# Expert v rows gathered by 32 slots of 4 tokens and summed on four column groups of TensorE, eight half-steps behind the u rows

**Profile.** One profiled execution on the slowest core, in us unless ns is written; L12 is line 12 of the kernel. 1 busy time (PEld: TensorE's weight loads), 2 busy tenths in 40 slices (PEclk: granted clock), 3 DMA queues, 4 the chain that ended last, 5 costly groups with the idle time before them and its releaser, 6 DMA issues.

```text
span 2165.5 us, 19961 instructions
## 1 busy us (share of the span) xinstructions
PE 1668.6 (77%) x6372; PEld 990.3 (46%) x6372; DVE 1590.8 (73%) x3271; ACT 477.9 (22%) x1102; POOL 1258.5 (58%) x1129
## 2 busy tenths in 40 slices
PE   7999988994879864958787979698686774594545
PEld 6544656691434432336555656576434242131211
DVE  3532772297888985876799999978697887569775
ACT  1221333122524510211111121121161340111010
POOL 0000000006777787677678877877777777467775
PEclk9999967996989977979989999899898896797777
DMA  4211773237999999999999999999999999999997
GB/s 143 79 74 67 50 273 117 101 118 280 377 408 369 369 333 404 378 403 395 404 410 369 357 395 409 349 410 410 408 403 409 409 407 415 408 380 409 352 373 271
DMA packets 203512, 698.12 MB, mean 322 GB/s; under 512 B 37712, under 2 KB 51728, under 8 KB 194896
## 3 DMA queue, kind: packets, MB, share of 16 engines
q0 software_dynamic: 161504, 604.58, 72.1%
q1 hardware_dynamic: 41904, 92.27, 13.0%
HBM read 690.38 MB, written 10.55 MB: 324 GB/s over the span
## 4 chain that ended last, share of the span: by engine, by line
POOL 33%; PE 22%; DVE 19%; DMA 12%; issue 11%; SPq 1%; ACT 1%; DVEq 0%; POOLq 0%; ACTq 0%
POOL arena L792 17%; POOL arena L804 15%; PE bank L826 13%; DMA arena<-in_uv,arena 11%; PE bank L2152 8%; DVE arena L2053 4%; DVE arena L2071 2%; DVE arena L1793 2%; DVE arena L1790 2%; POOL arena L771 1%; PE bank L838 1%; DVE arena L1795 1%; DMA arena<-in_kwin 1%; SPq L2127 1%; DVE arena L1845 1%
## 5 line engine op out<-in xcount | busy, mean ns | idle before, releaser
L826 PE MATMUL bank<-arena 128*128 128x254 f32 (+15 forms) x4570 | 1306.3, 447 | 429.3 <-DMA arena<-in_uv,arena 289.1
L826 PEld LDWEIGHTS bank<-arena 128*128 128x128 f32 (+5 forms) x4570 | 745.3, 192 | 952.1 <-issue 663.8
L792 POOL DMA_INDIRECT arena<-in_uv,arena x544 | 616.9, 1134 | 371.5 <-DVE arena L1861 174.0
L2053 DVE CUSTOM_DVE_ANT_0 arena<-arena 128x1024 f32<-128x1024 f32 x544 | 649.2, 1225 | 237.8 <-DMA arena<-in_uv,arena 230.4
L804 POOL DMA_INDIRECT arena<-in_uv,arena x544 | 602.1, 1107 | 187.7 <-issue 155.8
L2071 DVE SCALAR_TENSOR_TENSOR arena<-arena 128x1024 f32<-128x1024 f32 x274 | 352.0, 1285 | 34.6 <-DMA arena<-in_uv,arena 25.1
L1657 ACT ACTIVATE arena<-arena 128x128 f32<-128x128 f32 (+1 forms) x265 | 90.9, 388 | 845.3 <-DVE arena L2063 845.1
L2152 PE MATMUL bank<-arena 128*128 128x272 f32 (+7 forms) x960 | 254.5, 454 | 19.0 <-DMA arena<-in_xT 8.0
L2152 PEld LDWEIGHTS bank<-arena 128*128 128x128 f32 (+2 forms) x960 | 151.1, 185 | 118.7 <-issue 86.2
L757 POOL DMA_DIRECT2D arena<-out_p_kc x2 | 1.4, 687 | 317.9 <-DMA out_s_C<-arena 317.9
L1361 ACT ACTIVATE arena<-bank 128x512 f32<-128x512 f32 (+6 forms) x230 | 110.7, 518 | 199.4 <-PE bank L838 162.5
(11 more groups left out here) (245 smaller groups left out, 756.9 us busy)
## 6 DMA issues: line engine op xcount, KB each, us to landing
arena<-in_w_pq SPq DMA_DIRECT2D x10, 2048.0 KB, 10.5
arena<-in_uv,arena POOLq DMA_INDIRECT x1088, 8.3
arena<-in_w_out SPq DMA_DIRECT2D x6, 2048.0 KB, 11.6
arena<-in_w_in SPq DMA_DIRECT2D x5, 2048.0 KB, 7.3
arena<-in_w SPq DMA_DIRECT2D x4, 2048.0 KB, 12.2
arena<-in_w_pq SPq DMA_DIRECT2D x8, 1024.0 KB, 18.4
arena<-in_subk SPq DMA_DIRECT2D x3, 1024.0 KB, 9.1
arena<-in_xT SPq DMA_DIRECT2D x2, 1088.0 KB, 7.8
```

The lines of the kernel that those rows point to most:

```text
L792: nc.gpsimd.indirect_dma_start(uv[buf(h, r)][:, 0:D], None, half_rows, bass.IndirectOffsetOnAxis(eidx_u[:, t, s0 + r:s0 + r + 1], 0))\
L826: return te.matmul(out, l, r, start=start, stop=stop)
L2053: last = ve.tensor_tensor_reduce(out=uv[b][:, 0:D], in0=uv[b][:, 0:D], in1=x_sb[:, t, :], scale=1.0, scalar=0.0, op0=ALU.mult, op1=ALU.add ...
```

**Timings so far.**

| what | value |
|---|---|
| median of three runs | 2173.1 us |
| profiled execution, its span | 2165.5 us |
| TensorE matmul busy | 1668.6 us, 77% |
| VectorE busy | 1590.8 us, 73% |
| ScalarE busy | 477.9 us, 22% |
| GpSimd busy | 1258.5 us, 58% |
| DMA moved | 698.12 MB, mean 322 GB/s |
| u dots on VectorE (line 2053) | 544 of 1225 ns, 649.2 us |
| v rows added on VectorE (line 2071) | 274 of 1285 ns, 352.0 us |
| diagonals on ScalarE (line 1657) | 265 of 388 ns, 90.9 us |
| a gather, from issue to landing | 8.3 us, median |

**Reference program.**

```python
def peer_ffn(x, w_pq, sub_keys, u_tab, v_tab):
    ...
        fs, fpos = lax.top_k(cand.reshape(PEER_BLOCK, PEER_HEADS, -1), PEER_TOPK)
        eidx = jnp.take_along_axis(cidx.reshape(PEER_BLOCK, PEER_HEADS, -1), fpos, axis=-1)
        g = jax.nn.softmax(fs, axis=-1)
        u = u_tab[eidx]
        v = v_tab[eidx]
        a = jax.nn.gelu(jnp.einsum('pd,phkd->phk', xb, u).astype(jnp.float32), approximate=False)
        return jnp.einsum('phk,phkd->pd', (g * a).astype(v.dtype), v)

def block_tail(x, mix, w_out, ln_g, ln_b, w_pq, sub_keys, u_tab, v_tab):
    h = layer_norm(ALPHA * x + mix @ w_out, ln_g[0], ln_b[0])
    return layer_norm(ALPHA * h + peer_ffn(h, w_pq, sub_keys, u_tab, v_tab), ln_g[1], ln_b[1])
```

**Change tried.** The u rows are fetched and used as before. A v gather now brings, for 4 tokens, the rows of 32 slots: a partition is a slot, and the indices come from a transpose of the index tile. A half-step of v covers 16 tokens (four column groups of 4) and 32 slots. Its four gathers are multiplied by four 32-column slices of a mostly zero weight matrix, each into its own 32 rows of the output banks; no v row is added on VectorE. Gelu, weights and their transpose are done once in eight half-steps, ScalarE copies them into the matrix (two of them, zeroed once by GpSimd, one again for the sample tile), and v stands eight half-steps behind u. The residual is added through a matmul with a scaled identity whose columns are permuted, ScalarE copies the sum out, and the output is written in pieces of 8 rows. GpSimd asks for the v rows of a half-step first, then for the u rows.

```diff
-        def rows_on_vector(h):
...
-        FSUM = [4 * h - VSUM[h] for h in range(N_HALL + 1)]
+        LAG_V = 8
+        N_STEP = N_HALL + LAG_V + 1
+        N_Q = N_HALL // 8
+        Y_AT = [H0[t + 1] + LAG_V + 1 for t in range(PT)]
...
-            for t in range(TILES):
+            for t in range(PT):
                 sp.wait_ge(s_fin, t + 1)
-                sp.dma_start(o["y"][t * P:t * P + ROWS[t], :], x_sb[0:ROWS[t], t, :]).then_inc(s_out, 16)
+                for k in range(4):
+                    for b in range(4):
+                        row, at = t * P + 32 * b + 8 * k, 32 * k + 8 * b
+                        sp.dma_start(o["y"][row:row + 8, :], x_sb[at:at + 8, t, :]).then_inc(s_out, 16)
...
+            def load_v(g):
+
+                t = half_slots(g)[0]
+                if g >= 2:
+                    pool.wait_ge(s_free, g - 1)
+                for k in range(4):
+                    c = 32 * ((g - H0[t]) // 8) + 8 * k + g % 8
+                    nc.gpsimd.indirect_dma_start(uv[buf(g, k)][:, D:2 * D], None, half_rows,
+                                                 bass.IndirectOffsetOnAxis(vidx_u[:, t % 3, c:c + 1], 0),
+                                                 element_offset=D).then_inc(s_vr[buf(g, k)], 16)
+
+            pool.wait_ge(s_cpv, 2)
+            for z in range(2):
+                nc.gpsimd.memset(spread_w[z], 0.0).then_inc(s_sz, 1)
             pool.wait_ge(s_qf, 8)
             pool.wait_ge(s_idx, 1)
             load_u(0)
-            for h in range(N_HALL):
+            for h in range(N_STEP - 1):
                 if h == 0:
                     pool.wait_ge(s_sf, 8)
+                if h >= LAG_V:
+                    load_v(h - LAG_V)
                 if h + 1 < N_HALL:
                     if h + 1 in H0:
                         pool.wait_ge(s_idx, H0.index(h + 1) + 1)
                     load_u(h + 1)
-                load_v(h)
...
+            def add_half(g):
+
+                t, n, j = half_slots(g)[0], g // 8, g % 8
+                pe_eng.wait_ge(s_sw8, n + 1)
+                if g in H0[:PT]:
                     for c2 in range(2):
+                        mm(PB[c2][:, :], alpha_p, x_sb[:, t, c2 * 512:c2 * 512 + 512], True, False)
+                for k in range(4):
+                    pe_eng.wait_ge(s_vr[buf(g, k)], 16 * (g // 2 + 1))
+                for c2 in range(2):
+                    for k in range(4):
+                        c = 32 * (8 * k + j)
+                        last = mm(PB[c2][q32[k], :], spread_w[n % 2][:, c:c + 32],
+                                  uv[buf(g, k)][:, D + c2 * 512:D + c2 * 512 + 512],
+                                  g == H0[PT], g + 1 in H0 or g + 1 == N_HALL)
+                last.then_inc(s_free, 1)
...
+            for h in range(N_STEP):
                 for _ in range(pieces_at(h)):
                     next(todo)
-                if h in H0[1:]:
-                    pe_eng.wait_ge(s_lv, NORMS.index(("out", H0.index(h) - 1)) + 1)
-                half_rows(h)
+                if h in Y_AT:
+                    pe_eng.wait_ge(s_yc, Y_AT.index(h) + 1)
+                if h > LAG_V:
+                    add_half(h - LAG_V - 1)
...
+            def spread_weights(n):
+
+                if n < 2 or n == N_Q - 1:
+                    act.wait_ge(s_sz, 2 if n < 2 else 3)
+                act.wait_ge(s_w8, n + 1)
+                if n >= 2:
+                    act.wait_ge(s_free, 8 * (n - 1))
+                if n < N_Q - 1:
+                    for b in range(4):
+                        r = slice(32 * b, 32 * b + 32)
+                        dst = spread_w[n % 2][r, :].rearrange("p (k c) -> p k c", k=4)[:, :, 8 * b:8 * b + 232:33]
+                        last = sc.activation(dst, w_slot[r, n % 2, :].rearrange("p (k j) -> p k j", k=4), ACT.Copy)
+                else:
+                    last = sc.activation(spread_w[n % 2][:, 0:1024:33], w_slot[:, n % 2, :], ACT.Copy)
+                last.then_inc(s_sw8, 1)
...
-                link(ve.tensor_scalar(eidx_u[:, t, 0:ns], fa[:, 0, 0:ns], 2.0, None, ALU.mult))
+                ve.tensor_scalar(eidx_u[:, t % 2, 0:ns], fa[:, 0, 0:ns], 2.0, None, ALU.mult)
+                link(ve.transpose(ff[:, 0, 0:ns], fa[:, 0, 0:ns]))
+                if t >= 3:
+                    dve.wait_ge(s_free, H0[t - 2])
+                link(ve.tensor_scalar(vidx_u[:, t % 3, 0:ns], ff[:, 0, 0:ns], 2.0, None, ALU.mult))
...
+            def weigh_rows(n):
+
+                t, s0 = half_slots(8 * n)
+                dve.wait_ge(s_gl, n + 1)
+                link(ve.tensor_tensor(dots[:, n % 2, :], dots[:, n % 2, :], gw[:, t % 2, s0:s0 + 32], ALU.mult))
+                if n >= 2:
+                    dve.wait_ge(s_sw8, n - 1)
+                ve.transpose(w_slot[:, n % 2, :], dots[:, n % 2, :]).then_inc(s_w8, 1)
                 settle(s_w8)
-                for r in range(ND[h]):
...
-                        last = ve.scalar_tensor_tensor(acc_v, uv[b][:, D:2 * D], w8[:, b:b + 1], acc_v,
-                                                       ALU.mult, ALU.add)
```

More of the change, by code:

```diff
@@ L168, in program @@
         g_ln = pl.take(4 * D).rearrange("p (k d) -> p k d", k=4)
-        eidx = pl.take(TILES * SLOTS).rearrange("p (t s) -> p t s", t=TILES)
+        eidx = pl.take(2 * SLOTS).rearrange("p (t s) -> p t s", t=2)
         eidx_u = eidx.bitcast(U32)
-        gw = pl.take(TILES * SLOTS).rearrange("p (t s) -> p t s", t=TILES)
+        vidx = pl.take(3 * SLOTS).rearrange("p (t s) -> p t s", t=3)
+        vidx_u = vidx.bitcast(U32)
+        gw = pl.take(2 * SLOTS).rearrange("p (t s) -> p t s", t=2)
+        dots = pl.take(2 * 32).rearrange("p (z s) -> p z s", z=2)
+        w_slot = pl.take(2 * 32).rearrange("p (z s) -> p z s", z=2)
+        alpha_p = pl.take(128)
+        pl.take(128)
         stat = pl.take(TILES * 2 * 16)
@@ L326, in program @@
         half_at = ring_at + 8192
-        tail_at = ring_at - 8 * 128 - 24
+        tail_at = ring_at - 8 * 128
         pk = Place(mid, tail_at)
@@ L398, in program @@
         SC = [SC_0, SC_1, SC_l[:, 0], SC_l[:, 1]]
[L401 to L405, removed]
+        p6 = Place(ring_at)
         uv = [p6.take(2 * D) for _ in range(NR)]
@@ L525, in program @@
         s_w8 = sem("weights_done")
-        s_dg = sem("diagonals_done")
-        s_y = sem("experts_summed")
+        s_yc = sem("experts_sum_copied")
+        s_sz = sem("spread_weights_zeroed")
+        s_sw8 = sem("weights_spread")
         s_fin = sem("y_done")
@@ L631, in program @@
         NORMS = [("in", 0), ("in", 1)]
-        for h in range(N_HP):
+        for h in range(N_STEP):
             NORMS += [("in", t) for t, k in ((2, K_LN[2]), (3, K_LN[3]), (PT, K_NORM)) if AFTER[k] == h]
-            if h in H0[1:]:
-                NORMS.append(("out", H0.index(h) - 1))
-        NORMS += [("out", PT - 1), ("out", PT)]
+            if h in Y_AT:
+                NORMS.append(("out", Y_AT.index(h)))
+        NORMS += [("out", PT)]
         fills = [0]
@@ L792, in load_u @@
                     nc.gpsimd.indirect_dma_start(uv[buf(h, r)][:, 0:D], None, half_rows,
-                                                 bass.IndirectOffsetOnAxis(eidx_u[:, t, s0 + r:s0 + r + 1], 0))\
+                                                 bass.IndirectOffsetOnAxis(eidx_u[:, t % 2, s0 + r:s0 + r + 1], 0))\
                         .then_inc(s_ur[buf(h, r)], 16)
[L796 to L806, removed]
+            def load_v(g):
[10 more added lines that the diff above has]
+                nc.gpsimd.memset(spread_w[z], 0.0).then_inc(s_sz, 1)
             pool.wait_ge(s_qf, 8)
@@ L817, in rest_gpsimd @@
                     load_u(h + 1)
-                load_v(h)
+                if h == 8 * (N_Q - 1) + 3:
+                    pool.wait_ge(s_free, 8 * (N_Q - 2))
+                    nc.gpsimd.memset(spread_w[(N_Q - 1) % 2], 0.0).then_inc(s_sz, 1)
                 for n in issue.get(h, ()):
@@ L1320, in pieces @@
                 yield
[L1322 to L1333, removed]
-                    for c2 in range(2):
[L1335 to L1343, removed]
+            def add_half(g):
+                t, n, j = half_slots(g)[0], g // 8, g % 8
+                pe_eng.wait_ge(s_sw8, n + 1)
+                if g in H0[:PT]:
+                    for c2 in range(2):
+                        mm(PB[c2][:, :], alpha_p, x_sb[:, t, c2 * 512:c2 * 512 + 512], True, False)
+                for k in range(4):
+                    pe_eng.wait_ge(s_vr[buf(g, k)], 16 * (g // 2 + 1))
+                for c2 in range(2):
+                    for k in range(4):
+                        c = 32 * (8 * k + j)
[3 more added lines that the diff above has]
+                last.then_inc(s_free, 1)
@@ L1664, in rest_scalar @@
+            id4 = ident.rearrange("p (b k j) -> p k b j", b=4, k=4)
+            sc.activation(alpha_p.rearrange("p (k b j) -> p k b j", k=4, b=4), id4, ACT.Copy, scale=ALPHA)
+            todo = pieces()
```

(46 more changed lines are left out.)

29 lines of the change are left out of this document (9 added, 20 removed).

**Estimate beforehand.** The gather stream was taken as the bound, with only GpSimd's waits to gain: 496.5 + 73 + 127 x 11.8 + 63 + 20 = 2151 us of span, and the timed median 8 above: 2158 us, range 2090 to 2215.

**Effect.** The edit cost 6.1% of the run time.

The changed kernel takes 2306.2 us, the median of four runs (2302.1 to 2309.8), against 2171.3 us before (now the median of four runs; 2173.1 us is that of the first three): 1.061 times the time, 95% interval 1.058 to 1.065. The forecast was 2158 us, within 2090 to 2215.

The account below looks back on a forecast made before the run.

Parts of the forecast that it names:

- The stream of gathers bounds the kernel: Middle of the span: 1088 gathers keep DMA 0.99 to 1.02 busy; most of VectorE's 352 us is not on the path.
- Two thirds of GpSimd's 67.8 us of waits go: GpSimd's waits, 0.5 us per half-step: two thirds vanish, giving 11.8 us per half-step instead of 12.13 us.
- The strongest way to the other side: GpSimd's waits stay, pace stays 12.13 us, both ends cost 136 us: 2200 us; slower by over 1% got 0.29.
- The ends: Start with only u fetched, 73 us; nine half-steps of v after the last u, 63 us; last gather to end, 20 us.
- Eight matmuls of 4.1 us in series: TensorE, per half-step: eight 32-column matmuls at 0.52 us each take 4.1 us, less if the four column groups overlap.
- The new gathers: GpSimd's gather stream: the change takes no byte off it; no extra cost for the new gathers is named.

**Why the prediction was wrong: the v buffers come free a step late, and u queues behind them.**

**What happened.** The change made the kernel 6.1% slower (2306 us against 2171 us) because GpSimd, which issues all gathers in order, now waits 273 us for TensorE to free v buffers, against 30 us before, and the DMA engines run dry meanwhile. (GpSimd's whole waits for TensorE and VectorE rose by 230 us, and shorter gathers gave 97 us back: 133 us, about the loss.) Two things do this together. TensorE frees a v buffer only one step ahead of the next gather into it, behind a piece of unrelated work; and GpSimd asks for v first, so that wait also holds the u gathers, on which VectorE's dots, and behind them its share of the next pieces, depend. The loop closes on itself. Taking away either of the two gave back nearly everything: with v multiplied ahead of TensorE's pieces the kernel took 2175.6 us, with v asked for a step later 2177.9 us, with u asked for first 2188.5 us, each against 2171 to 2173 us of the kernel before. Put into the kernel before, a multiplication one step later cost 1.2%, the order v, u 2.5%, both together 12.9%.

The trace of the changed kernel shows one turn of the loop. In its timeline (start, length, engine, line, operation, count, and in brackets the idle time before and who ended it), around 800 us:

```profile
787.27 3.64 PE L834 MATMUL bank<-arena 128*32 128x512 f32 x16 [6.58 <-DMA arena<-in_uv,arena]
...
807.17 2.29 DVE L1862 TENSOR_TENSOR arena<-arena 128x2048 f32<-128x2048 f32 x1
809.50 2.29 DVE L1864 TENSOR_TENSOR arena<-arena 128x2048 f32<-128x2048 f32 x1
811.82 2.29 DVE L1865 TENSOR_REDUCE arena<-arena 128x128 f32<-128x2048 f32 x1
...
814.15 0.94 POOL L793 DMA_INDIRECT arena<-in_uv,arena  x1 [0.31 <-issue]
...
816.23 0.42 DVE L1938 TENSOR_TENSOR arena<-arena 128x248 f32<-128x248 f32 x1
...
816.70 1.92 PE L846 MATMUL bank<-arena 128*31 128x128 f32 x8 [25.79 <-DVE arena L1938]
818.55 7.32 PE L834 MATMUL bank<-arena 128*32 128x512 f32 x48
...
822.40 0.94 POOL L804 DMA_INDIRECT arena<-in_uv,arena  x1 [7.31 <-PE bank L834]
...
827.37 0.94 POOL L793 DMA_INDIRECT arena<-in_uv,arena  x1 [0.31 <-issue]
...
833.79 1.23 DVE L2077 CUSTOM_DVE_ANT_0 arena<-arena 128x1024 f32<-128x1024 f32 x1 [12.44 <-DMA arena<-in_uv,arena]
```

TensorE is done with a half-step of v at 790.9 us and then idle for 25.8 us. The next v had been asked for from 789.7 to 794.8 us; between 785 and 830 us a gather lands 5.6 us after its issue in the median, so this v was there from about 801 us (an estimate). But the next instruction in TensorE's program is a matmul of the attention, which needs VectorE's line 1938; and VectorE, in its own order, first does the dots of u, up to 807.2 us, and a piece of retrieval (lines 1862 to 1865). Only then, at 818.6 us, does TensorE come to v, and GpSimd, idle since 815.1 us, goes on at 822.4 us. The u gathers follow from 827.4 us, and VectorE, idle for 12.4 us, has its next u row at 833.8 us. The busy share of the DMA engines over these 45 us, in 40 slices of 1.1 us, shows what it costs; from 820 to 823 us they do nothing:

```profile
DMA  9999588997999989898889998699971000479999
```

The Trainium skill, page "PSUM — Partial Sum Buffer", section "Engine vs sequencer instructions", says that the queues of the other engines are strict first-in-first-out and that TensorE's matmuls start and complete in program order; the trace agrees: for some 16 of these 25.8 us a v that had landed stood behind work that wasn't ready.

**Point by point.**

- "The stream of gathers bounds the kernel, and VectorE's 352 us of v rows are mostly off the path": right. With v off VectorE it stood idle 717 us for u rows, and even with the loop repaired (v multiplied ahead of the pieces) the kernel only came back to 2176 us, at 12.03 us a half-step against 12.13 us before. The bytes moved are the same, 698 MB.
- "Two thirds of GpSimd's 67.8 us of waits go, so a half-step takes 11.8 us": this is the step that failed. A half-step took 13.00 us, and the waits rose to 298 us. I took the waits of the kernel before as a stock from which a relief can only take. But they are a result of how many steps lie between freeing a buffer and wanting it, and the diff changes just that: the wait on the half-step two before is kept in GpSimd, and TensorE's use is moved one step back. It could be counted in the diff: what GpSimd waits for in step h TensorE does in step h - 2 before, in step h - 1 after. And a smaller fault lies in the same step: with v multiplied ahead of TensorE's pieces a half-step still took 12.03 us, not 11.8 us, and GpSimd waited 162.5 us. The DMA engines were busy 1.00 to 1.03 in most stretches then, so fewer waits on GpSimd had little to give.
- The strongest way to the other side named the right wait (GpSimd ahead of u on v) but priced it at no more than the old pace of 12.13 us, 2200 us in all. It assumed that a wait moved in front can't make the pace worse than it was. It did, by 0.9 us a half-step.
- The ends: right. 73 us forecast and 66.2 us measured for the steps of u alone, 63 and 61.4 us for the tail, 20 and 19.8 us from the last gather. They are also why the kernel with v multiplied ahead of the pieces isn't faster than before: its last u gather starts 1594 us after the first, 44 us sooner than before (1638 us), and from there to the end it takes 80 us instead of 31 us.
- "Eight matmuls of 4.1 us in series, less if the column groups overlap": the series figure was wrong, since the trace counts two records for one such matmul (16 for eight), so it should have been 8.3 us (16 x 130.1 / 252). The overlap is real and saved it: with v multiplied ahead of the pieces a half-step took 2.4 us with four groups and 6.8 us with all in one, and the kernel 2176 us and 2353 us. That narrow matmuls were not the loss is shown by the kernels with v multiplied earlier or asked for later, which do them all in 2174 to 2178 us.
- The new gathers, 32 slots of 4 tokens, were taken to cost what the old ones cost: right. Gathering one slot of 128 tokens again, with everything else as changed, took 2302 us.

**What stays open.** Why both faults together cost the kernel before twice as much (12.9%) as they cost the changed one (6.1%) wasn't tested; the same-step use of v in the old scheme, whose weights hang on that step's dots, is a guess. In the changed kernel the four buffers of a half-step are also freed all at once, by one count behind the last of the eight matmuls, where before each was freed by itself; the loss goes away with this left as it is, but what it adds was not tested. The kernel with v ahead of the pieces, with tile 1's retrieval out of the first eight steps and more buffers for the last v half-steps took 2166.8 us, and 2157.3 us with u asked for first; these 9 us were not traced to a place.

**What to carry to other kernels.**

When a diff moves a consumer in one engine's program, count for each ring buffer how many steps now lie between the release and the wait for it, and what stands in front of the release in that program; a step less can cost more than the engine time that the change saves. In a queue that serves two streams, ask first for the stream on which other work depends, and put the instruction that frees its buffers ahead of work that may wait. Here the DMA engines were busy at 0.98 to 1.02 already, and taking v off VectorE came with a gain of 0.1 us of 12.1 us a half-step; the gain that there was in the end (0.8%, 2157.3 us) came only with both ends mended and u asked for first, and its parts against the kernel before were not told apart.

**What the hardware showed that was not expected.**

Eight matmuls of 128x32 by 512 columns on four column groups took 1.92 us where the granted clock was 1.00, the 2.4 GHz level, and 3.64 us where it was 0.50, the 1.2 GHz level (from 787.2 to 790.9 us; 0.57 is the mean of the six us shown):

```profile
786.00:792.00 6.00, 3.64 (x16) 0.68 (x16) 5.83 (x6) 0.00 (x0) 4.91 (x4) 0.57 0.88 305
914.00:918.00 4.00, 1.92 (x16) 0.50 (x16) 3.65 (x5) 0.11 (x1) 3.08 (x4) 1.00 1.04 419
```

The first came after TensorE had waited 6.6 us for v, the second after 1.2 us. Over 500 to 700 us TensorE was busy 113.6 us at a granted clock of 0.59 after the change, and 154.5 us at 0.86 before. This was not the loss: with v multiplied ahead of TensorE's pieces the same stretch has 0.60, and the kernel took 2175.6 us. The Trainium skill, page "TensorE: Matmul & The Clock Gate", section "Part 3: Packing small matmuls — row/col tiling", says that matmuls on different tiles of the array run at the same time; the traces agree. With v ahead of the pieces the group of these matmuls was busy 460.1 us on four column groups and 1056.8 us with all of them on one; less some 130 us of other matmuls of this shape (an estimate from the kernel before) that is 2.8 times the pace, at a mean granted clock of 0.80 with four groups and 0.92 with one.
